# Attention output projections as split products in a two-block network kernel

### What is the reference?

```python
o_a = o_a.transpose(0, 2, 1, 3).reshape(B, S, MLA_HEADS * MLA_V_DIM) @ w_mla_o
...
o_b = o_b.transpose(0, 2, 1, 3).reshape(B, S, MOBA_WIDTH) @ w_moba_o
...
u = causal_depthwise_conv(u, conv_dw_w, conv_dw_b)
u = jax.nn.silu(layer_norm(u, conv_ln_g, conv_ln_b))
o_c = u @ w_conv_pw2 + b_conv_pw2
g = jax.nn.sigmoid(gate_logits.reshape(B, S, N_BRANCH, D_MODEL))
merged = g[:, :, 0] * o_a + g[:, :, 1] * o_b + g[:, :, 2] * o_c
return merged @ w_out
```

### What was edited?

The units of `oa_` and `ob_` are now split as the others are. The attention outputs are no longer copied to a float32 tile `attn`. ScalarE copies them from PSUM, rounded, to the first half of `h_split` (`hr[:, 0]`), and VectorE subtracts that from PSUM to give the second half (`hr[:, 1]`), in `output_rests`, a function that the second network's attention had already and that now serves both. The PSUM bank of a pair of heads is free after VectorE's subtraction, and no longer after ScalarE's copy; the first projection waits for the last subtraction. Seven of the eight subtractions stand within the attention's loop, the last one behind it.

```diff
 def is_split(name):
-    return name is not None and not name.startswith(("mod", "uq", "uk", "uv", "pw2", "oa_", "ob_"))
+    return name is not None and not name.startswith(("mod", "uq", "uk", "uv", "pw2"))
...
-        attn = part(0, 8 * SEQ, c=8, t=SEQ)
...
                 def attended(m):
                     out = take_bank((p, "oab", m))
                     if m == 0:
-                        pe.wait_ge(scalar_done, A.at(("read", ((p, "at"), "o", 7))))
-                    linear(out[:, 0:SEQ], f"oa_{l}", 4, m, lambda k: attn[:, k, :])
-                    linear(out[:, SEQ:TOK], f"ob_{l}", 4, m, lambda k: attn[:, 4 + k, :], (p, "oab", m))
+                        pe.wait_ge(vector_done, V.at(("read", ((p, "at"), "o", 7))))
+                    linear(out[:, 0:SEQ], f"oa_{l}", 4, m, lambda k: h_of(k, slice(SEQ, TOK)))
+                    linear(out[:, SEQ:TOK], f"ob_{l}", 4, m, lambda k: h_of(4 + k, slice(SEQ, TOK)), (p, "oab", m))
...
                 attention((p, "at"), 16, 2, per_query,
-                          lambda c: attn[:, c, :], gates_behind)
+                          lambda c: hr[:, 0, c, SEQ:TOK], gates_behind, True)
...
+            def output_rests(p, c, t):
+
+                dve.wait_ge(scalar_done, A.at(((p, "at"), "oh", c)))
+                nc.vector.tensor_tensor(hr[:, 1, c, t], bank(((p, "at"), "o", c))[:, 0:SEQ], as_f32(hr[:, 0, c, t]), ALU.subtract)\
+                  .then_inc(vector_done, V.mark(("read", ((p, "at"), "o", c))))
...
-                attention((p, "at"), 16, 2, per_query, taps_within)
+                attention((p, "at"), 16, 2, per_query, taps_within,
+                          lambda t: output_rests(p, (t - 3) // 2, slice(SEQ, TOK)) if t >= 4 and t % 2 == 0 else None)
+                output_rests(p, KD - 1, slice(SEQ, TOK))
...
-                    def output_rests(c):
-                        dve.wait_ge(scalar_done, after(A, ((p, "at"), "oh", c)))
-                        nc.vector.tensor_tensor(hr[:, 1, c, 0:SEQ], bank(((p, "at"), "o", c))[:, 0:SEQ],
-                                                as_f32(hr[:, 0, c, 0:SEQ]), ALU.subtract)\
-                          .then_inc(vector_done, V.mark(("read", ((p, "at"), "o", c))))
-
                     attention((p, "at"), 16, 1, lambda t: rs[:, 32 + t:33 + t],
-                              last=lambda t: output_rests((t - 3) // 2) if t >= 4 and t % 2 == 0 else None)
-                    output_rests(KD - 1)
+                              last=lambda t: output_rests(p, (t - 3) // 2, slice(0, SEQ)) if t >= 4 and t % 2 == 0 else None)
+                    output_rests(p, KD - 1, slice(0, SEQ))
```

### What did one profiled run look like?

The page is one execution under the profiler, slowest core; times in us unless marked ns, Lnnn a source line. Parts: engine busy times, 40 slices in busy tenths (PEclk is TensorE's granted clock), DMA queues, the critical chain, the costliest instruction groups (busy, mean ns, idle before and its releaser), DMA issues.

```text
span 2657.5 us, 38810 instructions
## 1 busy us (share of the span) xinstructions
PE 2616.7 (98%) x15786; PEld 2246.2 (85%) x15786; DVE 1741.6 (66%) x2575; ACT 1092.4 (41%) x1699; POOL 67.8 (3%) x59
## 2 busy tenths in 40 slices
PE   8999999999999999999999999999999999999998
PEld 4789889877898898878888888888898888887997
DVE  5678777646887777666664458755677655387554
ACT  3545366534444665322233433222333222246543
POOL 0000000000000000100001010000000000100000
PEclk9999999999999999999999999999999999999999
DMA  8663467655535675454442214443435444232553
GB/s 329 222 204 102 155 213 254 208 200 186 200 106 175 220 257 188 151 212 174 150 175 88 95 63 152 174 151 134 145 131 186 174 159 151 87 111 72 175 183 111
DMA packets 120736, 440.10 MB, mean 166 GB/s; under 512 B 13296, under 2 KB 14704, under 8 KB 120176
## 3 DMA queue, kind: packets, MB, share of 16 engines
q1 hardware_dynamic: 120560, 437.63, 47.9%
HBM read 436.53 MB, written 1.05 MB: 165 GB/s over the span
## 4 chain that ended last, share of the span: by engine, by line
PE 94%; DVE 3%; ACT 1%; DMA 1%; issue 0%; SPq 0%; DVEq 0%; ACTq 0%
PE ps L668 24%; PE ps L670 23%; PE ps L669 23%; PE ps L672 15%; PE ps L665 5%; PE ps L666 3%; DMA ring<-stream 1%; PE ps L680 1%; DVE rests L1941 1%; DVE rs L2002 0%; DVE rt L2208 0%; DVE h_split L2058 0%; ACT heads L1409 0%; DVE rt L2049 0%; DVE area L2012 0%
## 5 line engine op out<-in xcount | busy, mean ns | idle before, releaser
L668 PE MATMUL ps<-h_split,heads 128*128 128x256 f32 (+1 forms) x3192 | 1031.7, 323 | 6.9 <-DVE rests L1941 3.3
L670 PE MATMUL ps<-h_split,rests 128*128 128x256 f32 (+1 forms) x3192 | 1014.9, 318 | 0.0
L669 PE MATMUL ps<-h_split,heads 128*128 128x256 f32 (+1 forms) x3192 | 1014.8, 318 | 0.0
L1941 DVE TENSOR_TENSOR rests<-ring,heads 128x1024 fp32r<-128x1024 f32 x548 | 666.3, 1232 | 194.1 <-ACT heads L1409 187.2
L1409 ACT ACTIVATE heads<-ring 128x1024 fp32r<-128x1024 f32 x548 | 568.0, 1055 | 475.5 <-PE ps L670 216.6
L668 PEld LDWEIGHTS ps<-h_split,heads 128*128 128x128 f32 x3192 | 609.8, 191 | 91.2 <-ACT rt L1578 15.1
L669 PEld LDWEIGHTS ps<-h_split,heads 128*128 128x128 f32 x3192 | 610.4, 191 | 41.7 <-issue 1.9
L670 PEld LDWEIGHTS ps<-h_split,rests 128*128 128x128 f32 x3192 | 610.0, 191 | 40.9
L668 PE MATMUL ps<-hid_split,heads 128*128 128x512 f32 (+1 forms) x660 | 236.7, 359 | 0.0
L670 PE MATMUL ps<-hid_split,rests 128*128 128x512 f32 (+1 forms) x660 | 235.8, 357 | 0.0
L669 PE MATMUL ps<-hid_split,heads 128*128 128x512 f32 (+1 forms) x660 | 235.7, 357 | 0.0
(11 more groups left out here) (231 smaller groups left out, 2598.7 us busy)
## 6 DMA issues: line engine op xcount, KB each, us to landing
ring<-stream SPq DMA_DIRECT2D x822, 512.0 KB, 3.5
consts<-constants SPq DMA_DIRECT2D x1, 1728.0 KB, 11.4
x_sb<-x_in SPq DMA_DIRECT2D x1, 1024.0 KB, 11.6
x_sb<-ctx_in SPq DMA_DIRECT2D x1, 1024.0 KB, 4.8
out<-area SPq DMA_DIRECT2D x1, 1024.0 KB, 4.8
consts<-constants SPq DMA_DIRECT2D x1, 704.0 KB, 9.3
cols<-columns SPq DMA_DIRECT2D x1, 538.5 KB, 10.1
cols<-columns SPq DMA_DIRECT2D x1, 157.5 KB, 2.4
```

The source lines that it names most:

```text
L668: nc.tensor.matmul(out, lhsT[0], rhs[0], start=first, stop=False)
L669: nc.tensor.matmul(out, lhsT[0], rhs[1], start=False, stop=False)
L670: ins = nc.tensor.matmul(out, lhsT[1], rhs[0], start=False, stop=last)
L1941: nc.vector.tensor_tensor(rests[:, u % RING, :], ring[:, u % RING, :], as_f32(heads[:, n % HEADS_RING, :]), ALU.subtract)\
```

### How fast was the old version?

| | |
|---|---|
| time, median of 3 runs | 2662.11 us (2660.88 to 2662.79) |
| span of the profiled execution | 2657.5 us |
| mean granted TensorE clock | 0.994 |
| TensorE matmuls busy | 2616.7 us (98%) |
| VectorE busy | 1741.6 us (66%) |
| ScalarE busy | 1092.4 us (41%) |
| share of TensorE in the chain that ended last | 94% |
| 254 to 290 us, after the first layer's attention | TensorE 34.52, VectorE 27.65, ScalarE 6.86 us busy of 36 |

### Faster or slower?

About level: a run takes 0.42% more time than it did.

The changed kernel took 2669.14 us (median of 4 runs, 2668.26 to 2673.66) against 2661.49 us before in the same rounds (2659.05 to 2662.79). The ratio on record is 1.0042, with a 95% interval of 1.0030 to 1.0054: slower, by 8 to 14 us. The two medians are 7.7 us apart, a ratio of 1.0029, so that the size of the loss is less certain than its sign. The profiled execution took 2669.73 us, its span is 2667.9 us and its mean granted clock 0.992.

What follows compares the result with a forecast made beforehand. TensorE was taken as the bound, 98% busy, with VectorE close behind after the attention. Each layer's mean 5 us later, less about 0.8 given back, left 4 us, 8 for both: 2669 us, 8 times in 10 between 2658 and 2677.

Steps and rivals of the forecast that it cites:

- slower by 8: Whole kernel: 8 us lost over both layers; slower by over 0.2% had a chance of 0.60, within 0.2% 0.27.
- What TensorE saves: Gate and projection pairs: 5.76 in place of 6.33 us, 0.57 us saved per projection, 9 us for sixteen without TensorE waits.
- How late the last tap comes: Last convolution tap, and the channel mean with it, in each layer: 10.2 - 5.2 = 5 us later.
- 5.2 of idle time: VectorE's waits for projections, 5.2 us, absorb added splits; another 2.4 us, before the last attention output, don't count.
- What the layer norm gives back: Two projections behind the mean: about 0.8 us of the 5 come back during VectorE's and ScalarE's layer norm chain.
- The forecast of 4 us a layer: Net loss in each layer: 5 us of lateness less about 0.8 us given back leaves 4 us.
- The other side: VectorE's splits slip into idle time before 254 us or behind the mean: 2655 us; faster had a chance of 0.13.

### Why was the prediction right, and where its sum was not?

**The outcome.** I forecast 2669 us, slower by 8, because the splitting of the projections' weights would make VectorE late with the convolution's taps behind the attention, and the channel mean would wait for the last of them. The kernel went from 2661.49 to 2669.14 us (ratio 1.0042, 1.0030 to 1.0054). That cause is shown: with VectorE's eight weight subtractions of each layer cut to 16 of 1024 columns, and all matmuls, copies and waits kept, the mean's wait fell from 4.5 to 1.0 us and the kernel took 2653.68 us, a ratio of 0.9973 (0.9962 to 0.9984; in the rounds of these experiments the kernel before took 2659.85 us). With the weights plain and only the attention outputs split it took 2659.34 us, a ratio of 1.0000.

**What TensorE saves.** I put it at 0.57 us for each projection, 9 us in all if TensorE never waited. In the changed kernel the last four gates and projections ahead of the mean take 11.66 us (277.06 to 288.72), 5.83 for a pair, where a pair took 6.33: 0.50 us. That saving is real, but none of it reaches the end of the six projections ahead of the mean, as forecast.

**How late the last tap comes.** The sum was 8 splits x 1.22 + 0.48 - 5.2 of idle time = 5 us a layer. This step was mis-sized: counted from the table load in the attention, the last tap comes 3.0 us later (293.26 against 289.79, less the 0.49 by which that load itself is later). Most of the error lies ahead of the first projection's result. For that part the sum has 3 x 1.22 + 0.48 us of work less 1.6 of the idle time, 2.5 us, and 1.1 was measured. The splits of the first three projections' weights don't add up there: they run while TensorE computes the first projection, whose result VectorE has to wait for in any case. Only the one ahead of the first projection counts, together with the last attention output's subtraction: TensorE waits 2.15 us for them in place of 0.52, and the first projection's own saving takes 0.5 back, so that VectorE gets its result 1.1 us later (260.96 against 259.38, less the same 0.49). From there to the last tap five more splits stand against 3.6 us of waits that were there before: 2.5 us by the sum, and 32.3 us in place of 30.4, so 1.9, by the traces, where splits in a row start 1.13 us apart. With the subtractions cut for the last five projections' weights alone (2656.76 us) the mean's wait fell from 4.5 to 1.0 us, and with those of the first three alone (2665.08 us) the first projection's fell from 2.2 to 1.1. Moving the splits of the first three ahead of the last attention output, with all work kept, brought nothing (2669.10 us): the first projection started only 0.2 us earlier, and then ran at a lower clock.

**What the layer norm gives back.** I put it at 0.8 us a layer for the two projections behind the mean. From the mean to the first product behind the layer norm took 13.30 us before and 14.77 in the changed kernel, where a fall of the clock hides what was saved. With that fall prevented (next point) it took 12.39 us, so that 0.9 is given back and this term held.

**What the sum left out.** A wait of 4.54 us on TensorE costs more than its length. Its granted clock fell from 1.00 to 0.50, that is from 2.4 to 1.2 GHz, and the mean and the next projection's first matmuls ran at that level: 3.19 us for the mean in place of 1.80. The Trainium skill, page "TensorE: Matmul & The Clock Gate", section "Part 1: The HAM clock gate", says that an idle array is clocked at half rate and that activity releases it; this trace agrees, with 0.50 behind the wait and 1.00 from 300 us on. With four matmuls put into the wait, and the mean waiting for the same tap, the stretch from the attention to behind the layer norm was 2.5 us shorter in the first layer and 2.1 in the second. So about half of the 4.8 and 4.5 us by which the change lengthens this stretch is the clock's. The whole kernel's time doesn't show it (2667.85 us, against 2659.85 for the kernel before in the same rounds).

The forecast of 4 us a layer thus came close for a reason that is only half the one given: the tap is 3 and not 5 us late, and the clock adds 2.1 to 2.5 that I hadn't counted. That these two errors nearly cancel is luck, and so is the hit on the microsecond: the two layers' stretches lost 9.3 us, the medians of the kernels lie 7.7 us apart, and the forecast was 8.

**The other side.** The strongest way to a faster kernel, splits that slip into VectorE's idle time and leave TensorE its saving (2655 us), is not what this order of work does. That it is about the right price is shown by the 2653.68 us with the subtractions cut, 6 us below the kernel before in the same rounds.

**What stays open.** The last us or so of difference between the kernels lies in shifts of 0.4 to 0.9 us around the next feed-forward stage, and in the clock's falls elsewhere; no experiment took these apart.

### What carries over to other kernels?

Fewer passes on the busiest engine pay only where the engine that prepares their operands has time right there: read the next engine's idle time in that stretch, and count only those added instructions that lie between the same two results, since work that ended before a result that VectorE had to wait for cost nothing here. An engine's share over the whole span (VectorE's 66%) says nothing of this. A new wait on TensorE of a few microseconds should be priced with the slower matmuls behind it, and independent matmuls put into the wait are a cheap test of that part.

### What did the runs show of the hardware that was not expected?

The clock falls behind short waits too, but not behind each. A wait of 2.15 us ahead of the first projection left the clock at 1.00 in both layers of the changed kernel. With the last five subtractions cut, the same wait of 2.16 us was followed by a clock of 0.50 in the first layer and by 1.00 in the second; in the kernel with the earlier splits a wait of 2.0 us was followed by a low clock in both layers, which made a projection of 2.95 us one of 4.44. The stretches around the first wait, with the last five cut, in the first layer (the wait ends at 258.74 us) and in the second (779.35); the clock is the third number from the end:

```profile
258.00:260.00 2.00, 1.26 (x9) 1.29 (x10) 2.00 (x3) 0.00 (x0) 0.00 (x0) 0.90 0.32 129
260.00:262.00 2.00, 2.00 (x11) 2.00 (x10) 2.00 (x2) 0.00 (x0) 0.00 (x0) 0.50 0.00 0
...
776.00:779.00 3.00, 1.19 (x11) 1.00 (x9) 1.36 (x2) 1.71 (x3) 0.00 (x0) 1.00 0.47 160
779.00:781.00 2.00, 1.66 (x14) 1.69 (x15) 2.00 (x3) 0.00 (x0) 0.00 (x0) 1.00 0.06 23
```

The price of one and the same wait varies as well: behind the mean's wait of 4.5 us, the way to the first product behind the layer norm took 14.77 and 14.44 us in the changed kernel's two layers and 13.87 with the first three subtractions cut, where it took 12.39 with the wait filled.

The Trainium skill, page "FP8 and Floating Point Precision", section "TensorE Precision Notes", says that a true float32 product takes four passes through the array. Three in place of four were worth less than a quarter here: the eight plain products of a projection took 3.40 us (two of them from 259.99 to 266.79 us before the change), the 24 split matmuls 2.92 (11.66 / 4), which is 0.86 of it.
